# The last convolution tap of the LRU branch, computed by GpSimd instead of ScalarE

## The chip, the cores and the metric

The kernel runs as one program on the 8 cores of one Trainium2 chip. Each core takes half of the rows of one of the four sequences: the core works through the whole sequence where every row is needed (keys, values, the recurrence) and through its own 256 of every 512 rows elsewhere. The cores do not talk to each other. The metric is the device time in microseconds of the slowest core, as the median of several runs.

## The reference, cut to what matters

One hybrid decoder layer. A combined projection gives queries, keys, values, the input xr of a recurrent branch and its gate gr. The change lies in the recurrent branch, in the causal convolution of width 4 that feeds the two gates and the recurrence:

```python
def causal_dwconv(x, w, b):
    K = w.shape[0]
    S = x.shape[1]
    xp = jnp.pad(x, ((0, 0), (K - 1, 0), (0, 0)))
    y = xp[:, 0:S] * w[0]
    for j in range(1, K):
        y = y + xp[:, j:j + S] * w[j]
    return y + b

    # in rg_lru(xb, ...), xb being the output of the convolution:
    r = jax.nn.sigmoid(jnp.einsum('bshi,hij->bshj', xh, w_a).reshape(B, S, LRU_WIDTH) + b_a)
    i = jax.nn.sigmoid(jnp.einsum('bshi,hij->bshj', xh, w_x).reshape(B, S, LRU_WIDTH) + b_x)
    log_a = -LRU_C * r.astype(jnp.float32) * jax.nn.softplus(-lam.astype(jnp.float32))
    a = jnp.exp(log_a)
    u = jnp.sqrt(-jnp.expm1(2.0 * log_a)) * (i * xb).astype(jnp.float32)
```

The tap w[3], which multiplies the row itself, and the bias b are the part that the change moves. Block-sparse attention, the output projection and the gated feed-forward layer with its own convolution follow in phases 2 and 3, which the change does not touch.

## The kernel before

There are three phases, each a block in which every engine runs its own list of instructions in a fixed order, with semaphores between them. Phase 1 (to some 750 us) is the projection and the recurrence, phase 2 (to some 1850 us) the attention, phase 3 the rest.

Phase 1 works on 16 tiles of 512 rows (index p). The projected features lie on the 128 partitions, in 4 chunks (index c) of 128x512. For each tile TensorE makes, in this order: keys K (4 matrices), queries Q, the recurrent input X (4), values V0 and V1, the gates R0 and R1, V2, V3, R2, R3, the block scores, G and I (the other gate), and between them the transposes of the normalised input rows of the next tile (line 330, PT). All these matrices go through a ring of five PSUM banks (RING); before a bank is used again TensorE waits until the engine that empties it is through, by the table `emptied`.

What happens to X of tile p:

- ScalarE (`xevac`) copies chunk c from PSUM to XR (line 556, 128x512 f32, behind a halo of 3 columns) and makes the last tap with the bias, XC = X * w[3] + b, from the same PSUM bank (line 557). Ahead of the first chunk it waits until the halo of XR is saved (xl_ok) and until the input gate of the tile before has read XC (ix_ok).
- VectorE (`conv2`) adds the three other taps to XC, from XR, six instructions for each pair of chunks (line 814): tap 2 of c and of c+1, then tap 1, then tap 0. Both inputs lie in SBUF. Between the two pairs it moves the first pair of transposed tiles of the next tile out of PSUM (line 779), and behind the second it saves the halo (line 822) and copies V2 and V3 out of PSUM (line 828).
- GpSimd (`to_bf16`) casts the finished XC to XCb (line 1039), which the gate matrices on TensorE read (line 376); for tiles 1 to 3 a product of 128x1024 (line 1049) stands between the casts of chunks 1 and 2.

Ahead of the convolution VectorE does, for the tile before, the input gate (line 838, reads XC), the choice of blocks, the product with the root (line 843) and four scans (line 855), with the key and query products (lines 789 and 800) in between. ScalarE does the squares and logarithms that the norms need, the root (lines 585 and 589), the row sums of squares for the tile after the next (line 503), V0 and V1 (line 563), and the tanh and exp of the gates. GpSimd's list for a tile is: save two columns of HT (line 1033), the two block means of the keys (line 1028), four casts, four squares (line 1043).

Of the kernel before, what the change touches and what calls it, by code (L numbers as in the profile page):

```python
# [9 lines left out]
AF = mybir.ActivationFunctionType  # L10
ALU = mybir.AluOpType
# [32 lines left out]
def build():  # L44
# [42 lines left out]
    out = nc.dram_tensor("out", [4096, D], F32, kind="ExternalOutput").ap()  # L87
# [9 lines left out]
    with contextlib.ExitStack() as top:  # L97
        def sem(name):
            return top.enter_context(nc.semaphore(name))
# [18 lines left out]
        X = [sbWI("X%d" % i, [128, 4, D]) for i in range(2)]  # L118
# [3 lines left out]
        CW = sbWI("CW", [128, 4, 4]); CB = sbWI("CB", [128, 4]); CLH = sbWI("CLH", [128, 4])  # L122
# [5 lines left out]
        with contextlib.ExitStack() as s1:  # L128
# [20 lines left out]
            XR = XRC[:, 0:2060].rearrange("p (c n) -> p c n", c=4)  # L149
            XC = XRC[:, 2060:4108].rearrange("p (c n) -> p c n", c=4)  # L150
            GT = sb("GT", [128, 4, 2048])
            R, I, AA, H = [GT[:, k, :].rearrange("p (c n) -> p c n", c=4) for k in range(4)]
# [26 lines left out]
            consts = ((LBA[:], lba), (LBX[:], lbx), (LAM[:], lam), (BDO[:], bdones), (WAF, wabd), (WXF, wxbd), (ONB[:], onesb),  # L179
                      (CW[:], cw), (CB[:], cb), (GQ[:], gq), (GK[:], gk), (FLG[:], flag), (PBT[:], pastb),  # L180
                      (TRI[:], tri), (MKH[:], mkh), (N2G[:], n2g), (MIXG[:], mixg))
# [13 lines left out]
            kt_ok = sem("kt_ok"); qt_ok = sem("qt_ok")  # L195
# [20 lines left out]
            order = [("K", 0), ("K", 1), ("K", 2), ("K", 3), ("Q", 0), ("Q", 1), ("X", 0), ("X", 1), ("X", 2), ("X", 3),  # L216
                     ("V", 0), ("V", 1), ("R", 0), ("R", 1), ("V", 2), ("V", 3), ("R", 2), ("R", 3),
                     ("G", 0), ("I", 0), ("I", 1), ("G", 1), ("I", 2), ("I", 3)]
            emptied = {"K": (kt_ok, 4), "Q": (qt_ok, 2), "X": (xt_ok, 4), "V": (v_ev, 2), "R": (r_ev, 4), "I": (i_ev, 4), "G": (g_ev, 2)}

            def slot(kind, p, c):
                return p * len(order) + order.index((kind, c))

            def bank(kind, p, c):
                return RING[slot(kind, p, c) % 5]
# [9 lines left out]
            with nc.Block() as block:  # L235
# [255 lines left out]
                def _(e):  # L491
# [59 lines left out]
                    def xevac(p, c):  # L551
                        e.wait_ge(x_mm, 4 * p + c + 1)
                        if c == 0 and p >= 1:
                            e.wait_ge(xl_ok, p)
                            e.wait_ge(ix_ok, p)
                        e.activation(out=XR[:, c, 3:515], in_=bank("X", p, c)[:], func=AF.Copy).then_inc(xr_ok, 1)
                        e.activation(out=XC[:, c, :], in_=bank("X", p, c)[:], func=AF.Identity, scale=CW[:, c, 3:4], bias=CB[:, c:c + 1]).then_inc(xt_ok, 1)

                    def vevac(p, t):
                        e.wait_ge(v_mm, 4 * p + t + 1)  # L560
# [70 lines left out]
                    for p in range(NP):  # L631
                        nxt = p + 1 < NP
                        if p == 0:
# [14 lines left out]
                            qln(0, 0)  # L648
                            qexp(0, 0)
                            xevac(0, 0)  # L650
                            qln(0, 1)
                            qexp(0, 1)
                            stats(1, 0)
                            stats(1, 1)
                            xevac(0, 1)
                            stats(1, 2)
                            stats(1, 3)
                            rstd(1)
                            xevac(0, 2)
                            norm(1, 0)  # L660
                            norm(1, 1)
# [353 lines left out]
                @block.gpsimd  # L1015
                def _(e):
                    o = Steps(e, p1_pool)
                    o.need(o.put(e.memset(KM[:], 0.0)))

                    def means(p):  # L1020
                        e.wait_ge(kt_ok, 4 * p + 4)
                        if p >= 1:
                            e.wait_ge(km_ok, 2 * p)
                        for s in range(2):
                            rows = slice(64 * s, 64 * s + 64)
                            if p >= 1 and s == 0:
                                e.wait_ge(gs_mm, p)
                            e.tensor_scalar(out=KM[rows, :, s, 2 * p:2 * p + 2], in0=KMF[p % 2][rows, :, :], scalar1=1.0 / 256, scalar2=None, op0=ALU.mult).then_inc(km_ok, 1)
                            e.wait_ge(km_ok, 2 * p + s + 1)

                    def keep_halo(p):
                        e.wait_ge(ht_ev, 4 * p + 4)
                        e.tensor_copy(HH[:, :, 2 * p:2 * p + 2], HT[p % 2][:, :, 254:256]).then_inc(hh_ok, 1)

                    def to_bf16(p, c):
                        e.wait_ge(xc_ok, 4 * p + c + 1)
                        if c == 0 and p >= 1:
                            e.wait_ge(i_mm, 4 * p)
                        e.tensor_copy(XCb[:, c, :], XC[:, c, :]).then_inc(xb_ok, 1)

                    def asquare(p, c):
                        e.wait_ge(a_ok, 4 * p + c + 1)
                        e.tensor_tensor(out=R[:, c, :], in0=AA[:, c, :], in1=AA[:, c, :], op=ALU.mult).then_inc(a2_ok, 1)

                    def scaled(p, n):
                        e.wait_ge(rs_ok, p + 1)
                        if p >= 1:
                            e.wait_ge(lr_out, 16 * p)
                        e.tensor_tensor(out=LRN[:, :, 0:n], in0=T1[:, :, 0:n], in1=RS[:, 0:n].unsqueeze(1).to_broadcast([128, 4, n]), op=ALU.mult).then_inc(lrn_ok, 1)

                    for p in range(NP):
                        keep_halo(p)
                        means(p)
                        to_bf16(p, 0)
                        to_bf16(p, 1)
                        if 1 <= p <= NL:
                            scaled(p - 1, 256)
                        to_bf16(p, 2)
                        to_bf16(p, 3)
                        for c in range(4):  # L1060
                            asquare(p, c)
                    scaled(NL, NH)
# [945 lines left out]
```

## Time and profile before

| | us |
|---|---|
| median of 3 runs (lowest 3028.02, highest 3110.15) | 3028.26 |
| profiled execution, its own time | 3022.78 |
| span of its slowest core (core 1) | 3021.2 |
| spans of the 8 cores | 3009.5 to 3021.2 |
| busy on the slowest core: PE, ACT, DVE, POOL | 2680.2, 2270.6, 1701.0, 563.3 |

The profile names the engines PE (TensorE matmuls), PEld (its weight loads), DVE (VectorE), ACT (ScalarE), POOL (GpSimd) and SP. The part that matters here is the left end of the 40 slices, 75.5 us each, whose digits are the busy share in tenths:

```profile
PE   5778888885599999999999996999999999999998
DVE  2788888886133333122111132777777777777776
ACT  1889999995499989999999995555555555555554
POOL 0222222221010001111000010222222222222222
```

Phase 1 fills the first nine to ten slices. In them ScalarE is the busiest engine by its digits, TensorE and VectorE come next, and GpSimd is mostly idle.

### The profile page before, as it was taken

How to read it: one execution, taken by the hardware profiler on the slowest of the kernel's cores; microseconds unless marked ns; L12 is line 12 of the kernel's file. 1: busy time of each engine (PE TensorE's matmuls, PEld its weight loads, DVE VectorE, ACT ScalarE, POOL GpSimd, SP SyncE). 2: the span in 40 equal slices, each digit the busy share in tenths (PEclk: the TensorE clock that was granted, in tenths of full speed). 3: DMA queues.
4: the chain of work that ended last, by engine and by line, in shares of the span. 5: the costliest groups of instructions: out<-in, count | busy, mean ns of one | idle time of the engine just before them, and what ended most of it. 6: DMA issues, size and time to landing. Idle time of an engine off the chain costs nothing. (4 is left out here: it accounts for less than half of the span.)

```text
span 3021.2 us, 76363 instructions; the slowest of 8 cores (3009.5 to 3021.2 us)
## 1 busy us (share of the span) xinstructions
PE 2680.2 (89%) x26151; PEld 1795.4 (59%) x26151; DVE 1701.0 (56%) x4124; ACT 2270.6 (75%) x3364; POOL 563.3 (19%) x702
## 2 busy tenths in 40 slices
PE   5778888885599999999999996999999999999998
PEld 2444454443366666666666663666666666666676
DVE  2788888886133333122111132777777777777776
ACT  1889999995499989999999995555555555555554
POOL 0222222221010001111000010222222222222222
PEclk8999999997699999999999997999999999999999
DMA  9423333321624144452202123111111211111100
GB/s 280 128 88 119 111 109 116 121 92 54 144 86 95 58 106 123 103 145 80 48 11 48 37 95 107 40 50 50 50 50 60 65 60 50 50 50 51 42 16 29
DMA packets 170517, 243.10 MB, mean 80 GB/s; under 512 B 12320, under 2 KB 134816, under 8 KB 168800
## 3 DMA queue, kind: packets, MB, share of 16 engines
q1 hardware_dynamic: 163344, 228.82, 25.9%
q0 software_dynamic: 4352, 8.46, 1.0%
q8 instruction: 222, 3.64, 0.5%
q10 hardware_dynamic: 2448, 0.94, 0.2%
q14 instruction: 151, 1.24, 0.1%
HBM read 175.39 MB, written 62.80 MB: 79 GB/s over the span
## 5 line engine op out<-in xcount | busy, mean ns | idle before, releaser
L1290 ACT ACTIVATE PP<-SB 128x1024 bf16<-128x1024 f32 (+1 forms) x1104 | 1007.9, 1107 | 54.7 <-PE SB L1231 40.1
L1580 PE MATMUL PU<-HT,WUP 128*128 128x258 bf16 x5632 | 700.3, 274 | 33.9 <-DVE ACC L1795 30.5
L1706 ACT ACTIVATE ACC<-PU,FCB,FCW 128x256 f32<-128x256 f32 x704 | 392.2, 563 | 445.5 <-PE PU L1580 444.8
L1580 PEld LDWEIGHTS PU<-HT,WUP 128*128 128x128 bf16 x5632 | 544.9, 98 | 204.7 <-issue 53.0
L1231 PE MATMUL SB<-HEAD 96*128 96x256 bf16 x4096 | 639.7, 276 | 9.3 <-issue 7.3
L1264 PE MATMUL OB<-HEAD,PP 128*128 128x65 bf16 x8576 | 450.5, 194 | 36.3 <-issue 4.2
L1264 PEld LDWEIGHTS OB<-HEAD,PP 128*128 128x128 bf16 x8576 | 360.4, 98 | 198.9 <-issue 183.9
L1794 DVE SCALAR_TENSOR_TENSOR ACC<-PU,FCW,ACC 128x256 f32<-128x256 f32 x704 | 336.4, 478 | 170.7 <-ACT ACC L1706 169.6
L1912 POOL TENSOR_TENSOR ACTT<-ACC 128x256 bf16<-128x256 f32 x352 | 260.7, 741 | 830.9 <-ACT ACC L1710 830.6
L1317 DVE RECIPROCAL RD<-OB 128x2 f32<-128x2 f32 x128 | 21.7, 170 | 654.4 <-PE OB L1264 653.9
L1795 DVE SCALAR_TENSOR_TENSOR ACC<-PU,FCW,ACC 128x256 f32<-128x256 f32 x704 | 340.2, 483 | 76.0 <-DVE ACC L1794 3.2
L1231 PEld LDWEIGHTS SB<-HEAD 96*128 96x128 bf16 x4096 | 329.2, 98 | 37.5 <-issue 5.8
L1399 POOL DMA_DIRECT2D AT_s<-AO x128 | 108.9, 851 | 927.2 <-DVE AO L1319 907.4
L1590 PE MATMUL PY<-HEAD,ACTT 128*128 128x512 bf16 x1024 | 252.0, 378 | 0.0
L338 PE MATMUL RING<-HT,WIN 128*128 128x512 bf16 x1024 | 237.9, 383 | 0.3 <-DVE WIN L771 0.3
L338 PEld LDWEIGHTS RING<-HT,WIN 128*128 128x128 bf16 x1024 | 100.5, 99 | 118.6 <-issue 5.8
L1590 PEld LDWEIGHTS PY<-HEAD,ACTT 128*128 128x128 bf16 x1024 | 98.4, 97 | 80.5
L1710 ACT ACTIVATE ACC<-ACC 128x256 f32<-128x256 f32 x352 | 143.1, 407 | 0.2
L814 DVE SCALAR_TENSOR_TENSOR XRC<-XRC,CW 128x512 f32<-128x512 f32 x192 | 136.3, 776 | 0.4
L1555 PE MATMUL PW<-WOUT,MIX 128*128 128x512 bf16 x512 | 124.2, 386 | 1.9 <-DVE XD L1773 1.9
L346 PE MATMUL RING<-HT,WIN 128*128 128x256 bf16 x1024 | 124.9, 276 | 0.0
L352 PE MATMUL RING<-WIN,HT 128*128 128x512 bf16 x512 | 119.4, 388 | 0.0
(215 smaller groups left out, 3017.8 us busy)
## 6 DMA issues: line engine op xcount, KB each, us to landing
X<-xs SPq DMA_DIRECT2D x16, 2048.0 KB, 10.8
STG<-w_up SPq DMA_DIRECT2D x22, 1024.0 KB, 5.5
STG<-w_ada SPq DMA_DIRECT2D x16, 1024.0 KB, 6.9
XD<-xs SPq DMA_DIRECT2D x16, 1024.0 KB, 5.1
out<-XD SPq DMA_DIRECT2D x16, 1024.0 KB, 4.9
STG<-w_down SPq DMA_DIRECT2D x11, 1024.0 KB, 5.0
GT<-w_in SPq DMA_DIRECT2D x8, 1024.0 KB, 14.7
KT_s<-KT SPq DMA_DIRECT2D x16, 512.0 KB, 2.9
```

The costliest lines, as they stand in the source:

```text
L338: ins = e.matmul(b[:], lhsT=WIN[:, kc, lo + c * 128:lo + (c + 1) * 128], rhs=HT[p % 2][:, kc, :], start=kc == 0, stop=kc == 7)
L814: ins = e.scalar_tensor_tensor(out=XC[:, c, :], in0=XR[:, c, j:j + 512], scalar=CW[:, c, j:j + 1], in1=XC[:, c, :], op0=ALU.mult, op1=ALU.add)
L1231: ins = e.matmul(s[:, t * 256:(t + 1) * 256], lhsT=KX[hb][0:96, j * 512 + t * 128:j * 512 + (t + 1) * 128], rhs=QX[hb][0:96, qc], start=Tr ...
L1264: ins = e.matmul(ob[:, qh, 0:65], lhsT=PP[n % 4][:, col:col + 128], rhs=vx[:, j * 4 + kt, :], start=False, stop=own_late)
L1290: e.activation(out=PP[n % 4][:, 0:w], in_=SB[n % 3][:, 0:w], func=AF.Exp, scale=0.125).then_inc(p_ok, 1)
L1580: ins = e.matmul(PU[n % 3][:, 0:258], lhsT=WUP[:, kc, lo:lo + 128], rhs=HT3[q % 2][:, kc, :], start=kc == 0, stop=kc == 7)
L1590: ins = e.matmul(PY[t * 2 + nh][:], lhsT=ACTT[n % 8][:, t * 128:(t + 1) * 128], rhs=wdn(m)[:, nh * 512:(nh + 1) * 512], start=m == 0, stop ...
L1706: e.activation(out=ACC[k % 3][:, half, :], in_=PU[n % 3][:, 0:256], func=AF.Identity, scale=FCW[:, mm, 0:1], bias=FCB[:, mm:mm + 1]).then_ ...
L1710: e.activation(out=ACC[k % 3][:, 0, :], in_=ACC[k % 3][:, 0, :], func=AF.Silu).then_inc(si_ok, 1)
L1794: d.need(d.put(e.scalar_tensor_tensor(out=ACC[k % 3][:, half, :], in0=PU[n % 3][:, 1:257], scalar=FCW[:, mm, 1:2], in1=ACC[k % 3][:, half, ...
L1795: e.scalar_tensor_tensor(out=ACC[k % 3][:, half, :], in0=PU[n % 3][:, 2:258], scalar=FCW[:, mm, 2:3], in1=ACC[k % 3][:, half, :], op0=ALU. ...
L1912: e.tensor_tensor(out=ACTT[k % 8][:], in0=ACC[k % 3][:, 0, :], in1=ACC[k % 3][:, 1, :], op=ALU.mult).then_inc(at_ok, 1)
```

## The change

ScalarE no longer makes the last tap. GpSimd makes it from the copied rows XR in SBUF (it multiplies by w[3] and adds b, per partition) in a new function `first_tap`, which it runs for the four chunks of a tile behind `keep_halo` and ahead of `means`. The wait for the input gate of the tile before (ix_ok) goes with it, and a bank of X counts as emptied once it is copied (xr_ok for xt_ok). What VectorE waits for stays as written: xt_ok, now given by GpSimd, and xr_ok.

```diff
-            emptied = {"K": (kt_ok, 4), "Q": (qt_ok, 2), "X": (xt_ok, 4), "V": (v_ev, 2), "R": (r_ev, 4), "I": (i_ev, 4), "G": (g_ev, 2)}
+            emptied = {"K": (kt_ok, 4), "Q": (qt_ok, 2), "X": (xr_ok, 4), "V": (v_ev, 2), "R": (r_ev, 4), "I": (i_ev, 4), "G": (g_ev, 2)}
...
                         e.wait_ge(x_mm, 4 * p + c + 1)
                         if c == 0 and p >= 1:
                             e.wait_ge(xl_ok, p)
-                            e.wait_ge(ix_ok, p)
                         e.activation(out=XR[:, c, 3:515], in_=bank("X", p, c)[:], func=AF.Copy).then_inc(xr_ok, 1)
-                        e.activation(out=XC[:, c, :], in_=bank("X", p, c)[:], func=AF.Identity, scale=CW[:, c, 3:4], bias=CB[:, c:c + 1]).then_inc(xt_ok, 1)
...
+                    def first_tap(p, c):
+                        e.wait_ge(xr_ok, 4 * p + c + 1)
+                        if c == 0 and p >= 1:
+                            e.wait_ge(ix_ok, p)
+                        if p == 0 and c == 0:
+                            e.wait_ge(const_in, 16 * len(consts))
+                        e.tensor_scalar(out=XC[:, c, :], in0=XR[:, c, 3:515], scalar1=CW[:, c, 3:4], scalar2=CB[:, c:c + 1], op0=ALU.mult, op1=ALU.add).then_inc(xt_ok, 1)
+
...
                     for p in range(NP):
                         keep_halo(p)
+                        for c in range(4):
+                            first_tap(p, c)
                         means(p)
                         to_bf16(p, 0)
                         to_bf16(p, 1)
```

The list of GpSimd for one tile from the fifth on, before (HH are the saved columns, KM the key means, EX holds XCb, XRC holds XR and XC, GT the gate tiles; in brackets the semaphores waited for):

```order
L1033 COPY HH<-HT 128x8x2 [waits ht_ev]
L1028 TENSOR_SCALAR KM<-KMF 64x4x2 [waits kt_ok,km_ok,gs_mm]
L1028 TENSOR_SCALAR KM<-KMF 64x4x2 [waits km_ok]
L1039 CAST EX<-XRC 128x512 [waits km_ok,xc_ok,i_mm]
L1039 CAST EX<-XRC 128x512 [waits xc_ok] x3
L1043 TENSOR_TENSOR GT<-GT 128x512 [waits a_ok] x4
```

The same list now:

```order
L1031 COPY HH<-HT 128x8x2 [waits ht_ev]
L1045 TENSOR_SCALAR XRC<-XRC,CW,CB 128x512 [waits xr_ok,ix_ok]
L1045 TENSOR_SCALAR XRC<-XRC,CW,CB 128x512 [waits xr_ok] x3
L1026 TENSOR_SCALAR KM<-KMF 64x4x2 [waits kt_ok,km_ok,gs_mm]
L1026 TENSOR_SCALAR KM<-KMF 64x4x2 [waits km_ok]
L1037 CAST EX<-XRC 128x512 [waits km_ok,xc_ok,i_mm]
L1037 CAST EX<-XRC 128x512 [waits xc_ok] x3
L1049 TENSOR_TENSOR GT<-GT 128x512 [waits a_ok] x4
```

Four instructions of 128x512 came in, and the key means and the casts stand behind them. The list of ScalarE around the X copies, before (SQR and PN belong to the query norm, J and ST to the row sums):

```order
L556 ACTIVATE XRC<-RING 128x512 [waits x_mm,xl_ok,ix_ok]
L557 ACTIVATE XRC<-RING,CB,CW 128x512
L545 ACTIVATE SQR<-PN 128x512 [waits qs_mm,kt_ok]
L549 ACTIVATE SQR<-SQR 128x512 [waits qln_ok]
L556 ACTIVATE XRC<-RING 128x512 [waits x_mm]
L557 ACTIVATE XRC<-RING,CB,CW 128x512
L556 ACTIVATE XRC<-RING 128x512 [waits x_mm]
L557 ACTIVATE XRC<-RING,CB,CW 128x512
L556 ACTIVATE XRC<-RING 128x512 [waits x_mm]
L557 ACTIVATE XRC<-RING,CB,CW 128x512
```

And now:

```order
L555 ACTIVATE XRC<-RING 128x512 [waits x_mm,xl_ok]
L545 ACTIVATE SQR<-PN 128x512 [waits qs_mm,kt_ok]
L549 ACTIVATE SQR<-SQR 128x512 [waits qln_ok]
L555 ACTIVATE XRC<-RING 128x512 [waits x_mm] x3
```

The four instructions that read PSUM a second time are gone, and nothing else moved on ScalarE. The lists of VectorE, TensorE and the DMA queue keep their order.

## Rows read from the trace of the kernel before

**Rows 1.** Busy us (count) of each engine, granted clock, DMA share, in one tile.

```profile
core 1: us, PE busy (x) PEld busy (x) DVE busy (x) ACT busy (x) POOL busy (x), PEclk, DMA share, GB/s
400.97:440.47 39.50, 34.06 (x220) 19.30 (x219) 32.54 (x74) 37.19 (x59) 8.83 (x12) 1.00 0.38 118
```

**Rows 2.** Grouped instructions, 100 to 710 us: count | busy us, mean ns | idle before, releaser.

```profile
L557 ACT ACTIVATE XRC<-RING,CB,CW 128x512 f32<-128x512 f32 x60 | 46.4, 773 | 0.0
L1043 POOL TENSOR_TENSOR GT<-GT 128x512 f32<-128x512 f32 x60 | 61.1, 1039 | 30.2 <-ACT GT L575 30.2
L363 PE MATMUL PN<-KSQ,BDO 128*128 128x512 bf16 x60 | 22.6, 377 | 52.8 <-ACT SQR L536 52.8
```

**Rows 3.** VectorE in order of time: start, us, instructions, idle before.

```profile
402.70 0.98 DVE L779 TENSOR_SCALAR HT<-PT,G,MT 128x512 bf16<-128x512 bf16 x2
410.83 2.29 DVE L838 SCALAR_TENSOR_TENSOR GT<-GT,XRC 128x2048 f32<-128x2048 f32 x1 [2.67 <-ACT GT L581]
418.60 2.29 DVE L843 TENSOR_TENSOR GT<-GT 128x2048 f32<-128x2048 f32 x1 [0.84 <-ACT GT L589]
429.44 1.28 DVE L855 TENSOR_TENSOR_SCAN GT<-GT,HS 128x512 f32<-128x512 f32 x1
431.42 4.06 DVE L814 SCALAR_TENSOR_TENSOR XRC<-XRC,CW 128x512 f32<-128x512 f32 x6
435.39 0.99 DVE L779 TENSOR_SCALAR HT<-PT,G,MT 128x512 bf16<-128x512 bf16 x2
436.30 4.06 DVE L814 SCALAR_TENSOR_TENSOR XRC<-XRC,CW 128x512 f32<-128x512 f32 x6
440.77 1.27 DVE L828 CAST VT<-RING 128x512 bf16<-128x512 f32 x2
```

**Rows 4.** TensorE in order of time, the same tile.

```profile
403.83 0.61 PE L330 MATMUL PT<-IDB,HN 128*128 128x128 bf16 x8 [1.05 <-DVE HT L779]
427.60 5.34 PE L338 MATMUL RING<-HT,WIN 128*128 128x512 bf16 x24
433.23 3.62 PE L352 MATMUL RING<-WIN,HT 128*128 128x512 bf16 x16
436.68 0.59 PE L376 MATMUL RING<-EX,WAB 128*128 128x512 bf16 x2
```

**Rows 5.** ScalarE in order of time, the same tile.

```profile
411.12 0.60 ACT L523 ACTIVATE KSQ<-RING 128x512 bf16<-128x512 f32 x1 [0.46 <-PE RING L338]
416.53 1.89 ACT L589 ACTIVATE GT<-GT 128x2048 f32<-128x2048 f32 x1
428.25 0.77 ACT L557 ACTIVATE XRC<-RING,CB,CW 128x512 f32<-128x512 f32 x1
433.04 0.60 ACT L556 ACTIVATE XRC<-RING 128x512 f32<-128x512 f32 x1 [0.46 <-PE RING L338]
435.27 0.60 ACT L563 ACTIVATE VT<-RING 128x512 bf16<-128x512 f32 x1
```

**Rows 6.** GpSimd in order of time, the same tile.

```profile
435.01 1.50 POOL L1039 CAST EX<-XRC 128x512 bf16<-128x512 f32 x2 [6.05 <-DVE XRC L814]
439.83 1.56 POOL L1039 CAST EX<-XRC 128x512 bf16<-128x512 f32 x2 [3.32 <-DVE XRC L814]
```

**Rows 7.** One instruction's ns (min/median/max) by tile, then the last tile in time.

```profile
L814 DVE SCALAR_TENSOR_TENSOR XRC<-XRC,CW x192: 737/742/2861, 85.8 to 712.2; 128x512 f32<-128x512 f32 x192
L1039 POOL CAST EX<-XRC x64: 607/660/4917, 91.5 to 714.5; 128x512 bf16<-128x512 f32 x64
707.57 5.39 DVE L814 SCALAR_TENSOR_TENSOR XRC<-XRC,CW 128x512 f32<-128x512 f32 x8
708.52 4.92 POOL L1039 CAST EX<-XRC 128x512 bf16<-128x512 f32 x1 [5.71 <-DVE XRC L814]
```

**Rows 8.** GpSimd, then VectorE, in order of time, at 193 us.

```profile
192.70 2.88 POOL L1049 TENSOR_TENSOR LRN<-EX,RS 128x1024 bf16<-128x1024 f32 x1 [0.54 <-ACT RS L603]
193.28 2.85 DVE L814 SCALAR_TENSOR_TENSOR XRC<-XRC,CW 128x512 f32<-128x512 f32 x1
```

## The prediction

> **What bounds the kernel now.** I read the busy times of one steady tile first, then the grouped instructions of the steady stretch of phase 1, then the tile in order of time, engine by engine. The change touches phase 1 alone, some 750 of the 3021.2 us, so what one of its 16 tiles gains or loses decides. A tile takes 39.50 us, of which ScalarE is busy 37.19, TensorE 34.06, VectorE 32.54 and GpSimd 8.83 [rows 1]. By these sums ScalarE looks like the bound, and GpSimd looks free. The order of time says otherwise.
>
> Walk one tile from where VectorE starts the input gate at 410.83. After it VectorE does the block choice and one key half, waits 0.84 us for the square root of ScalarE and starts L843 at 418.60; from there on it is busy without a gap through the scans, the convolution (431.42 to 440.4), the value copies (to 442.0) and the first L779 pair behind them, which ends at about 442.9 (the row at 402.70 is the same place one tile earlier) [rows 3]. TensorE waits for that pair, 1.05 us at 403.83, which is 443.3 in this tile [rows 4]. From there TensorE runs to the first K matrix of the next tile; ScalarE waits for it until 411.12, goes through a square, a table load, the logarithm and the exponential, ends the latter at 418.4 [rows 5], and VectorE goes on with L843 at 418.60. So the tile is a ring: about 25 us of VectorE (418.6 to 443.3), about 8 us of TensorE, about 7.5 us of ScalarE. **None of the four L557 instructions, which the change removes, is in that ring.** They lie between 428.25 and some 434.3, where ScalarE has the last X matrix to wait for: it sits idle before 433.04 [rows 5], because TensorE's three X matrices run until 432.9 [rows 4].
>
> **What goes.** 64 instructions L557 of 0.773 us [rows 2], 3.1 us a tile at most. What they give back: the first three end in the wait at 433.04, and only the fourth brings ScalarE to its next steps up to 0.77 us earlier. There it meets the first value matrix, which TensorE ends at about 435.0 (433.23 and half of 3.62) [rows 4], against a copy that runs at 435.27 [rows 5]: 0.3 us is left, and it is not in the ring. The wait of TensorE for ScalarE in the key sums is 52.8 us in all [rows 2], but it lies at 416 to 425, ahead of the X part. Banks of the ring come free one instruction earlier (xr_ok for xt_ok); TensorE waits for none of them. I cost all this at 0; what hides it is TensorE's row of X and V matrices and VectorE's unbroken row.
>
> **What comes.** 64 tensor_scalar of 128x512 on GpSimd. The trace has no such instruction. Nearest from below: the cast of the same 128x512, one input, 0.607 us at best [rows 7]. Nearest from above: the two-input product L1043 of the same size, 1.039 us [rows 2]. The tap has one input like the cast, but two operations and per-partition scalars, so I take 0.8. The Trainium skill (GPSIMD Engine Reference, section 3.1) gives about 1.8 cycles an element at best, which would be an estimated 0.77 us; the sum does without it. GpSimd is idle some 30 us a tile, so its own 3.2 us cost nothing. The wait for the tile before (ix_ok) moves along and is long over. Two things are not free.
>
> First, the taps feed VectorE. The X copies c0 and c1 would end at 428.4 and 430.1 (c1 half a microsecond earlier than now), so tap 0 and tap 1 end by 431.5 if they run at once, and VectorE, which comes at 431.42 and wants tap 1 at 432.1, does not wait. Copies c2 and c3 end at about 431.9 and 433.6, and tap 2 is wanted at 436.3. This would be on time too.
>
> Second, GpSimd and VectorE get in each other's way. The proof stands in this trace: at 192.70 a product of 128x1024 runs on GpSimd, and the L814 that starts at 193.28 takes 2.85 us in place of 0.74 [rows 7, 8], so 2.11 us are lost on VectorE. The other way round, at 708.52 a cast on GpSimd takes 4.92 us in place of 0.61 or 0.66 (the lowest and the median), because VectorE does eight L814 in a row and the cast gets its turn only behind the last [rows 7]. The Trainium skill says this as a rule (SBUF — State Buffer, section Who interferes with whom): a VectorE instruction with two SBUF inputs and a GpSimd instruction that reads SBUF exclude each other for the whole instruction, and the one that issued first has the port. The first of these rows agrees; in the second the cast came ahead of seven L814 and still lost, so the trace shows a worse case for GpSimd than that rule.
>
> Today the four casts of a tile hardly meet this: casts 0 and 1 run beside the two L779 (435.39 to 436.3), which read PSUM, casts 2 and 3 beside the value copies [rows 3, 6]. The taps are asked for elsewhere: tap 1 beside a scan (429.44 to 430.7), taps 2 and 3 while VectorE does L814 back to back from 431.42 to 435.39. All this VectorE time is in the ring. **Price if they take turns:** half of the 2.11 us, since the tap is half as long, is 1.05 us for a two-input instruction and at 0.8 us of tap about 0.8; twice that for taps 2 and 3 is 1.6. Taps 0 and 1 can hold back the scan and the first L814 by 0 to 0.3 us each, and the two small L1028 stand now behind the taps, inside the row of L814: 0.4 together. **Sum: 2.0 us a tile, 15 tiles: +30 us** (tile 0 waits for ScalarE anyway). Bounds of this case: 0.8 (two taps as long as a cast, 0.2 of each covered) and 2.9 us a tile (1.05 twice, 0.3 twice, 0.2), so +12 to +44.
>
> The profiled execution took 3022.8 us, so it would be 3052.8; the median of the runs before lies 5.5 us higher, and the figure to compare with it is **3058 us**.
>
> **Rivals.**
> *GpSimd is shut out* (slower by about 2%). If a tap loses every turn as the cast at 708.52 did, tap 2 waits until 435.39 and taps 2 and 3 use up the 0.9 us beside the two L779 in which casts 0 and 1 run now. The casts then wait through the second row of L814, until 440.4. The first R gate on TensorE needs cast 0; it runs at 436.68 now [rows 4] and would run at about 441.5, 4.8 us later. TensorE has nothing else to do, the value matrices V2 and V3 stand behind the gate, and VectorE's copies of them stand ahead of the transposed tile that TensorE waits for. Of the 4.8 us some 0.3 is slack: 4.5 us a tile, 14 tiles: +63, thus 3086, against the median 3091. It decides as soon as cast 0 comes more than a microsecond late. For it: 435.39 is the only gap in the row, and the cast of rows 7 lost seven turns. Against it: the product of rows 8 got between two L814. Its own range is +45 to +80.
>
> *ScalarE was the bound after all* (faster). Busy 94% of the tile; if the 3.1 us come off each of 15 tiles, it is -46 us: 2977, against the median 2982. It needs the ring to pass through ScalarE at 428 to 434. Against it: VectorE has no gap from 418.6 to 442.9, while ScalarE itself waits for TensorE at 433.04.
>
> *Nothing happens.* Tap 1 runs beside the query product behind the scan, which reads PSUM, taps 2 and 3 get port time that the L814 leave between them, and the tile stays at 39.5: 3023, against the median 3028. The pitch of the L814, 5.39 us for eight, leaves little between them [rows 7].
>
> **Chances.** Taking turns 0.47, shut out 0.31, nothing 0.15, ScalarE the bound 0.07. Two per cent, about what a measurement of this kernel can tell from no change, are 60.6 us. Taking turns and nothing are within it; of the shut-out case, whose middle is +63, I put 0.26 beyond it and add 0.02 for worse taps; of the ScalarE case 0.02 is beyond 2% on the other side. Faster 0.02, same 0.70, slower 0.28. The likeliest case alone reaches from 3040 to 3073; the range for 8 in 10 takes in most of "nothing" and of the shut-out case: 3020 to 3103.
>
> **What would show it.** The tile from one L822 to the next: 39.5 now, 41.5 by my sum, 44 if shut out, 36.4 if ScalarE bound it. ScalarE's busy time falls by 3.1 us a tile in all cases. Length of the new tensor_scalar: 0.6 to 1.05 when alone. L814: some of the first six of a tile lengthened by 0.5 to 1.0; if none is, and the casts come at 440, it is the shut-out case. TensorE ahead of the first R gate: no wait if they take turns, about 4 us if shut out. The forecast is wrong if the tap alone takes well over 1.1 us, since then VectorE waits at 432.1 too, or if TensorE's wait of 1.05 us shrinks without the tile growing.

## The result

The changed kernel is slower by 1.6%: the ratio of its runs to those of the kernel before is 1.0159 (95% interval 1.0115 to 1.0202), 3073.74 and 3078.61 us against 3028.02 and 3028.26. In its other four runs, of 3184 to 3252 us, the cores of one die had a lower granted clock; the ratio leaves these out, and the profile below is read on core 1, of the undisturbed die, whose span is 3068.8 us against 3021.2 before.

The whole difference is in phase 1. The last halo copy stands at 713.1 us before and at 759.8 now; what follows takes 2308 and 2309 us.

Three tiles of the changed kernel in the view of busy times (to be held against [rows 1]; the stretches run from halo copy to halo copy):

```profile
core 1: us, PE busy (x) PEld busy (x) DVE busy (x) ACT busy (x) POOL busy (x), PEclk, DMA share, GB/s
372.00:416.10 44.10, 37.13 (x220) 20.66 (x219) 33.77 (x74) 35.09 (x55) 14.10 (x16) 0.93 0.36 106
416.10:459.80 43.70, 35.72 (x221) 19.84 (x220) 33.70 (x73) 34.94 (x55) 14.73 (x16) 0.97 0.35 106
459.80:501.90 42.10, 33.46 (x214) 19.17 (x213) 33.70 (x73) 34.36 (x54) 15.48 (x16) 0.98 0.36 110
```

A tile takes 44.1, 43.7 or 42.1 us in place of 39.5. ScalarE is busy about 35 us and not 37.19, GpSimd about 14.7 and not 8.83: the change did what it says. VectorE is busy 1.2 us longer although it has no new instruction, and the granted clock is below 1.00. (In the shortest of the three it is 0.98 only because a fall that lengthens the next tile begins in its last microsecond and a half.)

GpSimd in order of time, the tile of 403 to 416 us (it answers to [rows 6]):

```profile
403.40 0.77 POOL L1045 TENSOR_SCALAR XRC<-XRC,CW,CB 128x512 f32<-128x512 f32 x1 [20.72 <-ACT XRC L555]
405.23 0.77 POOL L1045 TENSOR_SCALAR XRC<-XRC,CW,CB 128x512 f32<-128x512 f32 x1 [1.05 <-ACT XRC L555]
406.95 3.93 POOL L1045 TENSOR_SCALAR XRC<-XRC,CW,CB 128x512 f32<-128x512 f32 x2 [0.95 <-ACT XRC L555]
410.86 0.22 POOL L1026 TENSOR_SCALAR KM<-KMF 64x8 bf16<-64x8 f32 x1
411.24 0.83 POOL L1026 TENSOR_SCALAR KM<-KMF 64x8 bf16<-64x8 f32 x1 [0.16 <-POOL KM L1026]
412.32 1.80 POOL L1037 CAST EX<-XRC 128x512 bf16<-128x512 f32 x2 [0.26 <-POOL KM L1026]
```

VectorE in the same stretch (to be held against [rows 3]):

```profile
406.00 4.41 DVE L812 SCALAR_TENSOR_TENSOR XRC<-XRC,CW 128x512 f32<-128x512 f32 x6
410.33 0.99 DVE L777 TENSOR_SCALAR HT<-PT,G,MT 128x512 bf16<-128x512 bf16 x2
411.24 4.76 DVE L812 SCALAR_TENSOR_TENSOR XRC<-XRC,CW 128x512 f32<-128x512 f32 x6
418.38 0.69 DVE L826 CAST VT<-RING 128x512 bf16<-128x512 f32 x1 [1.88 <-PE RING L352]
420.41 0.69 DVE L826 CAST VT<-RING 128x512 bf16<-128x512 f32 x1 [1.34 <-PE RING L352]
```

TensorE, with its waits (to be held against [rows 4]):

```profile
413.25 0.38 PE L376 MATMUL RING<-EX,WAB 128*128 128x512 bf16 x1 [1.54 <-POOL EX L1037]
414.27 0.38 PE L376 MATMUL RING<-EX,WAB 128*128 128x512 bf16 x1 [0.64 <-POOL EX L1037]
414.93 5.30 PE L352 MATMUL RING<-WIN,HT 128*128 128x512 bf16 x16
422.15 0.61 PE L330 MATMUL PT<-IDB,HN 128*128 128x128 bf16 x8 [1.25 <-DVE HT L777]
```

The busy view of the stretch behind these waits, granted clock third from the end:

```profile
415.00:418.50 3.50, 3.50 (x12) 1.27 (x10) 1.52 (x4) 3.49 (x7) 1.85 (x3) 0.54 0.03 7
418.50:421.00 2.50, 2.40 (x18) 1.13 (x16) 1.16 (x2) 0.72 (x2) 1.75 (x2) 0.96 0.00 0
```

Read together they tell the tile. Taps 0 and 1 take 0.77 us and are there when VectorE wants them. Taps 2 and 3 are asked for while VectorE does L812 back to back; together they take 3.93 us where two plain ones take 1.54. Three L812 pass before tap 2 gets in, the one in flight when it is asked for and two that start later; the next one, held up by it, takes 1.09 us in place of 0.74. They are through at 410.86, and only then the two small L1026 begin, beside the L777 pair, in the gap of VectorE's row that casts 0 and 1 had before. The second of them meets the next row of L812 and waits (0.83 us), and the casts follow at 412.32. TensorE, which wants cast 0 behind V1, waits 1.54 us and again 0.64 us (in most of the other steady tiles 1.84 and 0.64). Behind the wait its matrices V2 and V3 take 5.30 us for 16 products in place of 3.62 [rows 4], since the granted clock is 0.54 on the mean in that stretch, so at the lower of its two levels (1.2 of 2.4 GHz) for nearly all of it. VectorE's value copies stand behind V2 and V3, so VectorE, which had no gap here before, is idle for 1.88 and 1.34 us ahead of the two L826. The pair of transposed tiles stands behind the copies: TensorE gets it at 422.15, 6.0 us after the halo copy, where it was 2.9 before (400.97 and 403.83) [rows 1, 4].

The length of single instructions, by tile (compare [rows 7]):

```profile
L812 DVE SCALAR_TENSOR_TENSOR XRC<-XRC,CW x192: 733/747/2842, 82.9 to 759.0; 128x512 f32<-128x512 f32 x192
L1045 POOL TENSOR_SCALAR XRC<-XRC,CW,CB x64: 763/966/4156, 80.9 to 752.8; 128x512 f32<-128x512 f32 x64
```

### The profile page after: what moved, and what is told of

Its sections match the earlier page's. It is cut to its first block and busy times, and to the rows that moved or that the text cites. A ratio compares the mean times of both kernels' runs of the same rounds, so it can differ in the third digit from the quotient of the medians.

```text
span 3225.5 us, 76222 instructions; the slowest of 8 cores (3057.4 to 3225.5 us)
## 1 busy us (share of the span) xinstructions
PE 2855.6 (89%) x25945; PEld 1887.7 (59%) x26151; DVE 1736.3 (54%) x4124; ACT 2234.9 (69%) x3300; POOL 654.3 (20%) x766
## 5 line engine op out<-in xcount | busy, mean ns | idle before, releaser
L1588 PE MATMUL PU<-HT,WUP 128*128 128x258 bf16 x5632 | 804.2, 305 | 12.2 <-DVE ACC L1803 10.5
L1588 PEld LDWEIGHTS PU<-HT,WUP 128*128 128x128 bf16 x5632 | 608.8, 108 | 236.3 <-issue 118.4
L1598 PE MATMUL PY<-HEAD,ACTT 128*128 128x512 bf16 x944 | 286.1, 433 | 6.9
L338 PE MATMUL RING<-HT,WIN 128*128 128x512 bf16 x1007 | 231.3, 380 | 0.5 <-DVE WIN L769 0.3
L1598 PEld LDWEIGHTS PY<-HEAD,ACTT 128*128 128x128 bf16 x1024 | 109.3, 108 | 104.4 <-issue 92.1
L1045 POOL TENSOR_SCALAR XRC<-XRC,CW,CB 128x512 f32<-128x512 f32 x64 | 96.0, 1504 | 352.1 <-ACT XRC L555 352.1
L812 DVE SCALAR_TENSOR_TENSOR XRC<-XRC,CW 128x512 f32<-128x512 f32 x192 | 150.4, 849 | 0.4
L1563 PE MATMUL PW<-WOUT,MIX 128*128 128x512 bf16 x481 | 140.6, 438 | 5.0 <-DVE XD L1781 1.9
L352 PE MATMUL RING<-WIN,HT 128*128 128x512 bf16 x497 | 131.2, 423 | 0.2
```

What stands on the lines that cost most here:

```text
L338: ins = e.matmul(b[:], lhsT=WIN[:, kc, lo + c * 128:lo + (c + 1) * 128], rhs=HT[p % 2][:, kc, :], start=kc == 0, stop=kc == 7)
L812: ins = e.scalar_tensor_tensor(out=XC[:, c, :], in0=XR[:, c, j:j + 512], scalar=CW[:, c, j:j + 1], in1=XC[:, c, :], op0=ALU.mult, op1=ALU.add)
L1563: ins = e.matmul(PW[:], lhsT=MIX[:, kc, t * 128:(t + 1) * 128], rhs=WOUT[:, kc, nh * 512:(nh + 1) * 512], start=kc == 0, stop=kc == 7)
L1588: ins = e.matmul(PU[n % 3][:, 0:258], lhsT=WUP[:, kc, lo:lo + 128], rhs=HT3[q % 2][:, kc, :], start=kc == 0, stop=kc == 7)
L1598: ins = e.matmul(PY[t * 2 + nh][:], lhsT=ACTT[n % 8][:, t * 128:(t + 1) * 128], rhs=wdn(m)[:, nh * 512:(nh + 1) * 512], start=m == 0, stop ...
```

## The experiments

The numbers under "tile" are distances between halo copies, the mean of ten steady tiles (from the fifth halo copy to the fifteenth) over cores 0 to 3 of the profiled execution. The ratio is to the kernel before, measured on the same chip.

| kernel | tile, us | ratio and 95% interval |
|---|---|---|
| before | 39.36 | 1 |
| changed | 43.29 | 1.0159 [1.0115, 1.0202] |
| no tap at all | 39.37 | 0.9989 [0.9957, 1.0020] |
| spare taps on GpSimd | 41.52 | 1.0086 [1.0062, 1.0110] |
| memsets in place of the spare taps | 45.89 | 1.0266 [1.0242, 1.0291] |
| memsets, key means first | 39.28 | 0.9995 [0.9982, 1.0008] |
| taps 0 and 1 on GpSimd | 39.41 | 1.0003 [0.9990, 1.0015] |
| taps 2 and 3 on GpSimd | 43.35 | two runs only, lowest 3083.4 us |
| changed, with filler on TensorE | 42.21 | 1.0106 [1.0070, 1.0143] |
| changed, key means first | 40.49 | 1.0033 [1.0018, 1.0048] |
| before, pair ahead of the value copies | 38.46 | 0.9965 [0.9951, 0.9979] |
| taps 0 and 1, pair ahead | 38.49 | 0.9961 [0.9947, 0.9975] |
| changed, means first, pair ahead | 39.44 | 0.9994 [0.9985, 1.0004] |

### Is ScalarE's relief worth anything? No tap at all

```diff
-                        e.activation(out=XC[:, c, :], in_=bank("X", p, c)[:], func=AF.Identity, scale=CW[:, c, 3:4], bias=CB[:, c:c + 1]).then_inc(xt_ok, 1)
...
-                                ins = e.scalar_tensor_tensor(out=XC[:, c, :], in0=XR[:, c, j:j + 512], scalar=CW[:, c, j:j + 1], in1=XC[:, c, :], op0=ALU.mult, op1=ALU.add)
+                                ins = e.scalar_tensor_tensor(out=XC[:, c, :], in0=XR[:, c, j:j + 512], scalar=CW[:, c, j:j + 1], in1=XR[:, c, 3:515] if j == 2 else XC[:, c, :], op0=ALU.mult, op1=ALU.add)
```

> Nobody makes the last tap: ScalarE's L557 is gone, GpSimd gets nothing, and the first of the three VectorE taps takes XR in place of XC as its second input (same length of instruction), so the factor w[3] and the bias are left out. Theory (the ring VectorE - TensorE - ScalarE does not pass through L557): tiles stay at 39.3 to 39.5 us, total within 6 us of the kernel before, about 3022 to 3028. Rival (ScalarE was the bound and its relief is real, but eaten up by GpSimd in the changed kernel): up to 3.1 us less for each of 15 tiles, 36.4 us a tile, some 2980.

The steady tile is the same to 0.01 us, and the ratio holds 1. The busy view of 410 us of the steady stretch, without the tap:

```profile
290.00:700.00 410.00, 355.36 (x2262) 201.24 (x2260) 339.33 (x775) 358.67 (x554) 88.60 (x112) 1.00 0.35 110
```

And of the kernel before:

```profile
290.00:700.00 410.00, 354.26 (x2263) 200.61 (x2262) 337.32 (x768) 382.91 (x593) 87.61 (x110) 1.00 0.34 109
```

ScalarE is busy 358.67 us and not 382.91, 24 us less in ten tiles, and the steady tile is no shorter. The rival falls. (Ahead of the steady stretch, where a tile has more work, something is gained: the fifth halo copy comes 4 us earlier, on the mean of cores 0 to 3.)

### Is it the way X copy, tap, VectorE, or the meeting of the two engines? Spare taps

```diff
+                    def spare_tap(p, c):
+                        e.wait_ge(xr_ok, 4 * p + c + 1)
...
+                        e.tensor_scalar(out=SPR[:, c % 2, :], in0=XR[:, c, 3:515], scalar1=CW[:, c, 3:4], scalar2=CB[:, c:c + 1], op0=ALU.mult, op1=ALU.add).then_inc(sp_ok, 1)
...
+                        for c in range(4):
+                            spare_tap(p, c)
                         means(p)
```

> The kernel before, ScalarE keeps its tap; GpSimd makes the same four tensor_scalar from XR at the same place of its list, into a scratch tile that nobody reads. VectorE does not depend on them except at the halo copy. Theory (GpSimd and VectorE exclude each other at SBUF, the taps lose turns, the casts come late and so the R gates): nearly the whole loss of the changed kernel, tiles of 42 to 44 us, total +35 to +55 us. Rival (the loss is the longer way X copy - tap - VectorE): tiles stay within 0.3 us of 39.4, total within 6 us.

GpSimd in one tile:

```profile
405.26 0.77 POOL L1051 TENSOR_SCALAR KP<-XRC,CW,CB 128x512 f32<-128x512 f32 x1 [1.45 <-ACT XRC L557]
406.46 3.81 POOL L1051 TENSOR_SCALAR KP<-XRC,CW,CB 128x512 f32<-128x512 f32 x2 [0.42 <-ACT XRC L557]
410.24 0.65 POOL L1031 TENSOR_SCALAR KM<-KMF 64x8 bf16<-64x8 f32 x1
411.54 1.63 POOL L1042 CAST EX<-XRC 128x512 bf16<-128x512 f32 x2 [0.25 <-POOL KM L1031]
```

TensorE in the same tile:

```profile
412.30 0.38 PE L377 MATMUL RING<-EX,WAB 128*128 128x512 bf16 x1 [1.14 <-POOL EX L1042]
413.31 0.38 PE L377 MATMUL RING<-EX,WAB 128*128 128x512 bf16 x1 [0.64 <-POOL EX L1042]
```

VectorE needs nothing of these taps but that they are over at the halo copy, and yet the tile is 2.2 us longer, with the same picture: two taps in 3.81 us, the casts late, TensorE waiting 1.14 and 0.64 us. So the meeting of the engines makes more than half of the loss, not the longer way. The number fell short of the expected 42 to 44: in nine of the ten steady tiles of core 1 this kernel has no fall of the clock, and the casts come somewhat earlier in relation to V1.

### Does only reading matter? Memsets

```diff
-                        e.tensor_scalar(out=SPR[:, c % 2, :], in0=XR[:, c, 3:515], scalar1=CW[:, c, 3:4], scalar2=CB[:, c:c + 1], op0=ALU.mult, op1=ALU.add).then_inc(sp_ok, 1)
+                        e.memset(SPR[:, c % 2, :], 0.0).then_inc(sp_ok, 1)
```

> As the kernel with spare taps, but the four instructions are memsets of the same 128x512 tile: GpSimd is occupied at the same place and writes as much, but reads nothing from SBUF. Theory (it is GpSimd's reading beside VectorE instructions with two SBUF inputs that excludes): the memsets run in their plain time beside the L814, the casts keep their place in the gap at L779, tile 39.3 to 40.0 us, total within 10 us. Rival (only the place in GpSimd's list counts, or any GpSimd access to SBUF excludes): as with the spare taps, 42 to 44 us.

This is the worst of all, +80 us, and the theory's number failed. The memsets by their tile:

```profile
L1051 POOL MEMSET KP<- x64: 524/525/911, 82.3 to 784.8; 128x512 f32 x64
```

GpSimd in order of time:

```profile
418.47 0.53 POOL L1051 MEMSET KP<- 128x512 f32 x1 [0.67 <-ACT XRC L557]
420.20 0.53 POOL L1051 MEMSET KP<- 128x512 f32 x1 [1.20 <-ACT XRC L557]
420.69 1.25 POOL L1031 TENSOR_SCALAR KM<-KMF 64x8 bf16<-64x8 f32 x1
422.10 0.23 POOL L1031 TENSOR_SCALAR KM<-KMF 64x8 bf16<-64x8 f32 x1 [0.16 <-POOL KM L1031]
422.59 5.73 POOL L1042 CAST EX<-XRC 128x512 bf16<-128x512 f32 x3 [0.25 <-POOL KM L1031]
```

VectorE in the same tile:

```profile
421.78 0.99 DVE L780 TENSOR_SCALAR HT<-PT,G,MT 128x512 bf16<-128x512 bf16 x2
422.69 4.05 DVE L816 SCALAR_TENSOR_TENSOR XRC<-XRC,CW 128x512 f32<-128x512 f32 x6
```

TensorE in the same tile:

```profile
427.35 0.38 PE L377 MATMUL RING<-EX,WAB 128*128 128x512 bf16 x1 [4.12 <-POOL EX L1042]
```

The memsets themselves take 0.525 us in the midst of VectorE's L816 (the convolution taps, in this kernel's lines), by their median, 0.911 at most. But they follow ScalarE's copies, the last ends at 420.7, and the small L1031 behind it falls into the row and waits until 421.95. The cast is asked for at 422.59, still beside the last L780 and 0.1 us before the first L816 of the second row starts; it gets no turn in the whole row and ends at 427.2. TensorE waits 4.12 us. That is the shut-out rival of the prediction, complete, brought about by two instructions of 0.2 us in the wrong place. The next experiment takes this cause away:

```diff
+                        means(p)
                         for c in range(4):
                             spare_tap(p, c)
-                        means(p)
```

> The kernel with four memsets on GpSimd in place of the taps (ScalarE keeps the tap), with the key means ahead of the memsets. In the run before, the memsets themselves took 0.525 us beside L814 in flight and none of these was longer, but the first key mean behind them waited 1.25 us and cast 0 4.6 us. Theory (a GpSimd instruction that only writes does not exclude; the loss of that run came from the means and the cast, which read, being asked for at bad moments): the tile is back at 39.3 to 39.6 us, total within 6 us of the kernel before. Rival (GpSimd's writing costs VectorE or the casts too): 41 us or more.

GpSimd in order of time:

```profile
429.41 0.53 POOL L1051 MEMSET KP<- 128x512 f32 x1 [1.18 <-ACT XRC L557]
432.33 0.53 POOL L1051 MEMSET KP<- 128x512 f32 x1 [1.20 <-ACT XRC L557]
433.52 1.49 POOL L1042 CAST EX<-XRC 128x512 bf16<-128x512 f32 x2 [0.66 <-DVE XRC L816]
```

39.28 us and a ratio of 1: four memsets beside the same VectorE instructions cost nothing once nothing that reads is pushed into the row. The Trainium skill (SBUF — State Buffer, section Who interferes with whom) says that a VectorE instruction with two SBUF inputs contends with a GpSimd instruction that reads SBUF, not with one that only writes; the trace agrees, 0.525 us for the memset in the midst of L816 against 2.25 us and more for tap 2.

### Which taps cost? Two halves

In both kernels the other two taps stay on ScalarE, from PSUM, with a semaphore of their own (xa_ok). For taps 0 and 1 on GpSimd the main lines are:

```diff
+                        if c in (2, 3):
+                            if c == 2 and p >= 1:
+                                e.wait_ge(ix_ok, p)
+                            e.activation(out=XC[:, c, :], in_=bank("X", p, c)[:], func=AF.Identity, scale=CW[:, c, 3:4], bias=CB[:, c:c + 1]).then_inc(xa_ok, 1)
...
-                        for c in range(4):
+                        for c in (0, 1):
                             first_tap(p, c)
```

> GpSimd makes the taps of chunks 0 and 1 only, ScalarE those of chunks 2 and 3 from PSUM as before. Theory (taps 0 and 1 run beside the query products and small copies, ahead of the row of L814, and only taps 2 and 3 meet that row): tile 39.3 to 40.0 us, total -3 to +10 us. Rival (each tap costs its share): half of the loss, +24 us, 40.9 us a tile.

> GpSimd makes the taps of chunks 2 and 3 only, ScalarE those of 0 and 1 from PSUM. Theory (the loss comes from taps 2 and 3, which are asked for inside the first row of L814): the tile is 41.3 us or more, total at least +30 us. Rival (the loss needs all four, since four taps make GpSimd's list too long): below 40.5 us a tile, total below +18 us.

The taps by their tile, 0 and 1 on GpSimd:

```profile
L1054 POOL TENSOR_SCALAR XRC<-XRC,CW,CB x32: 765/948/1268, 82.2 to 702.4; 128x512 f32<-128x512 f32 x32
```

And 2 and 3 on GpSimd:

```profile
L1054 POOL TENSOR_SCALAR XRC<-XRC,CW,CB x32: 759/1917/3963, 94.1 to 756.9; 128x512 f32<-128x512 f32 x32
```

Taps 0 and 1 alone: median 0.948 us against 0.765 at best (each is asked for while VectorE is in one instruction, tap 1 in a scan, and gets in behind it), tile 39.41, nothing lost. Taps 2 and 3 alone: median 1.917, tile 43.35, the whole loss of the steady tile. It is not the number of instructions on GpSimd but the moment at which they are asked for.

### Where the loss splits: the clock, and the key means

```diff
+                        if kind == "R" and c < 2 and p >= 1:
+                            for _ in range(7 if c == 0 else 2):
+                                e.matmul(b[:], lhsT=W[:, c, :], rhs=HT[p % 2][:, c, :], start=True, stop=True)
                         e.wait_ge(xb_ok, 4 * p + c + 1)
```

> The changed kernel, and TensorE does seven matrix products of 512 columns ahead of its wait for the first cast, two ahead of the second; they go into the bank that the gate then overwrites, some 1.9 us of work in a wait of 1.5 and 0.6 us. In the changed kernel some tiles of the steady stretch have a granted clock of half for 3.4 us behind that wait, and these tiles take 43.7 to 44.1 us in place of 42.1. Theory (the idle time of TensorE makes the clock fall): no such stretch from tile 4 on, all tiles near 42.1 to 42.4, 8 to 14 us less than the changed kernel. Rival (the two lengths come from the order in which GpSimd and VectorE get their turns): the tiles of 43.7 stay, no gain, or 0.3 us a tile lost to the filler.

The busy view of the steady stretch, changed kernel:

```profile
290.00:710.00 420.00, 343.55 (x2116) 192.98 (x2117) 324.83 (x713) 339.65 (x524) 137.19 (x140) 0.97 0.34 104
```

And with the filler:

```profile
290.00:700.00 410.00, 349.77 (x2192) 196.09 (x2190) 328.81 (x718) 337.68 (x521) 140.64 (x143) 1.00 0.37 107
```

With TensorE busy for most of the wait (0.33 and 0.21 us of it are left in most tiles of core 1), the clock stays at 1.00, and 36 of the 40 steady tiles of cores 0 to 3 take 42.1 to 42.4 us; the two lengths of the changed kernel are gone. By the ratios the filler gives back 16 us, a little more than the 8 to 14 expected. The fall of the clock is worth 43.29 - 42.21 = 1.1 us a tile, and it needs the idle time of TensorE. That is not all it needs: the changed kernel has these waits in every steady tile, but only six or seven of the ten on a core are of the long kind, and no run shows what picks them.

```diff
+                        means(p)
                         for c in range(4):
                             first_tap(p, c)
-                        means(p)
```

> The changed kernel with the two small key means (L1026) ahead of the four taps in GpSimd's list, where they stood before (they can run at 427, ahead of the first X copy). Theory (the small means behind tap 3 take the gap at L777 from the casts): cast 0 comes in the gap, the wait of TensorE ahead of the first R gate goes below 0.3 us, no stretch of half clock in the steady tiles; what stays is the time that the taps take from the L812, 0.7 to 1.5 us a tile. Tile 40.2 to 41.2 us, total +12 to +28 us against the kernel before. Rival (the taps alone make the casts late): the tile stays at 42 or more.

GpSimd, one tile:

```profile
478.46 3.94 POOL L1045 TENSOR_SCALAR XRC<-XRC,CW,CB 128x512 f32<-128x512 f32 x2 [0.42 <-ACT XRC L555]
482.35 1.61 POOL L1037 CAST EX<-XRC 128x512 bf16<-128x512 f32 x2
```

VectorE:

```profile
475.81 1.66 DVE L853 TENSOR_TENSOR_SCAN GT<-GT,HS 128x512 f32<-128x512 f32 x1
478.17 4.77 DVE L812 SCALAR_TENSOR_TENSOR XRC<-XRC,CW 128x512 f32<-128x512 f32 x6
483.77 4.05 DVE L812 SCALAR_TENSOR_TENSOR XRC<-XRC,CW 128x512 f32<-128x512 f32 x6
```

TensorE:

```profile
483.56 0.38 PE L376 MATMUL RING<-EX,WAB 128*128 128x512 bf16 x1 [0.34 <-POOL EX L1037]
```

Cast 0 now follows tap 3 directly and comes at about 483.4. TensorE waits 0.34 us and not 1.54; the clock of core 1 does not fall in the steady tiles. The total, +10 us by the ratio, is a little under the +12 to +28 expected. What is left is 40.49 - 39.36 = 1.1 us a tile, and it is in VectorE's first row: 4.77 us for six L812 in place of 4.06 [rows 3], two turns given away at 0.35 us each, and the scan ahead of it, which takes 1.66 us in place of 1.28 [rows 3], a third. The second row has its 4.05 us back.

### A shorter ring

```diff
-                        vevac(p, 2)
-                        vevac(p, 3)
                         if nxt:
                             ht_evac(p + 1, 1)
+                        vevac(p, 2)
+                        vevac(p, 3)
+                        if nxt:
                             ht_evac(p + 1, 2)
```

> The kernel before, and VectorE moves the second pair of transposed tiles out of PSUM (L779) ahead of its two value copies (L828), in place of behind them; TensorE waits 1.05 us a tile for exactly this pair. Theory (the ring runs over VectorE's convolution and value copies to this pair): the wait of TensorE at the third transpose round goes from 1.05 to below 0.1 us, tile 38.2 to 38.7 us, total -8 to -16 us. Rival (another part of the ring takes over at once): tile above 39.0, no difference.

> Taps of chunks 0 and 1 on GpSimd, 2 and 3 on ScalarE, with the same move of VectorE's pair. Theory (ScalarE is off the ring here too): the same tile as the kernel with the move alone, within 0.2 us. Rival (with VectorE's part of the ring shorter, ScalarE is next, and 1.5 us less on it now pay): 0.3 to 1.0 us a tile faster than the move alone, total -5 to -15 us beyond it.

> All four taps on GpSimd, the key means ahead of them, and the move of VectorE's pair. Theory: the three L812 that lose a turn to GpSimd cost 1.05 us a tile in VectorE's row, and the move gives 0.8 to 1.0 back: tile 39.4 to 39.8 us, total -3 to +10 us against the kernel before, slower than the move alone. Rival (with four taps less on ScalarE the whole relief pays once VectorE's row is shorter): below 38.5 us a tile.

TensorE of the kernel before with the pair moved:

```profile
434.58 0.61 PE L330 MATMUL PT<-IDB,HN 128*128 128x128 bf16 x8
```

The wait of TensorE at the third transpose round is gone (no bracket at 434.58, against 1.05 us at 403.83 in [rows 4]), the tile is 38.46 us, and the kernel is 0.35% faster than the one before, interval clear of 1. This is the ring of the prediction, cut by 0.9 us at the place where it said that it runs. (Its parts, given there as about 25, 8 and 7.5 us, are 24.7, 7.3 and 7.5 by its own rows, which is the tile of 39.5.) With taps 0 and 1 on GpSimd beside it the tile is the same, 38.49: ScalarE is not next. Its ratio, 0.9961, is the lowest of the study, but not apart from 0.9965. With all four taps the tile is 39.44, one microsecond above the move alone: the price of the meeting stays.

## Why the prediction was right, and where not

The forecast was 3058 us, +30, from 3020 to 3103; measured is +1.6% or some +48 us, about 3076, inside the range, between the forecast case and the shut-out case. It lies above the +12 to +44 of the forecast case and is inside only because the range was drawn to take in the shut-out case too. The direction and the ring were right; that the number came so close was in part luck, as the steps show:

- *The removal is worth nothing, since the ring does not pass through L557.* Shown: no tap at all gives 39.37 us; and the ring itself is shown by the kernel that shortens it. ScalarE's busy time fell by 24 us in some ten tiles and not by 3.1 us in each, as its instructions overlap a little.
- *The tap takes 0.8 us.* It takes 0.763 to 0.77 alone. The estimate from the Trainium skill (GPSIMD Engine Reference, section 3.1) was 0.77, and the trace agrees.
- *Taps 0 and 1 cost little, taps 2 and 3 nearly all.* Shown by the two halves.
- *If they take turns, VectorE loses 0.8 us for each of taps 2 and 3, 1.6 us a tile.* Missed in kind and in size. VectorE loses 0.35 us for a turn, less than half of what was worked out by halving the 2.11 us of the two-input product [rows 8]; and tap 2 does not take the next turn but lets three L812 pass first. The right picture is half of each case: GpSimd waits as in [rows 7], then gets in. (In [rows 7] the cast lost six turns and not seven: of the eight L814 two had begun when it was asked for.) A turn costs 0.35, and the changed kernel gives up one in the first row and two in the second, some 1.1 us of VectorE's time. But behind the second row VectorE waits for V2 and V3 in any case, in every steady tile, so only the turn of the first row is sure to lengthen the tile.
- *The small L1028 behind the taps, inside a term of 0.4 us.* This is the step that failed. They take the gap at L777 and push the casts into the second row; putting them ahead brings 43.29 to 40.49. Of these 2.8 us, 1.7 go with the late casts and 1.1 with the clock (42.21 with filler; the split takes the filler to cost nothing).
- *TensorE ahead of the first R gate: no wait if they take turns, 4 us if shut out.* It was 1.54 to 1.84 and 0.64. The point given for the shut-out case (cast 0 more than a microsecond late) was passed: cast 0 ends at 413.1 us, 1.9 behind the start of the second row at 411.24, where before both casts were through 0.2 us behind that start [rows 3, 6]. But the casts then won their turns, so that 4.5 us did not come; they did in the kernel with memsets, where the forecast of that rival, 44 us a tile, was even too low (45.89, clock included).
- *The fall of the clock.* It was not in the prediction at all.

So the sum of 2.0 us a tile is half of the 3.9 measured: one of its terms was twice too large, and two were missing. Taken away one after the other, the clock is worth 1.1 us (43.29 to 42.21), the late casts 1.7 (42.21 to 40.49), and 1.1 are left (40.49 to 39.36), which in that last kernel are turns. This is the split in the order of the experiments; in the changed kernel itself these parts overlap, since VectorE's waits for V2 and V3 hide two of its three turns. Ten tiles of the 15 carry +39 of the +47 us.

What stays open is what decides which engine gets the next turn. Tap 2 let three L812 pass in most steady tiles (2.25 to 2.55 us), five in one tile of core 1 (4.03 us), and the cast of the memset kernel the whole row; the casts of the changed kernel got in right behind the L812 in flight. No run here varied the moment of asking in small steps.

## What to carry to other kernels

An engine that is 94% busy need not be the bound: walk the ring of one tile and count which instructions lie in it before moving any. Work moved to GpSimd is cheap only where VectorE is not doing instructions with two SBUF inputs back to back; look at the moment at which it will be asked for, and at every small instruction that it pushes back in GpSimd's list, since two of 0.2 us a tile in the wrong place cost 80 us here. And price a wait of TensorE with what its clock may lose behind it.

## What the runs showed of the hardware

- A GpSimd instruction of 128x512 that gets in between two VectorE instructions of that size with two SBUF inputs costs VectorE 0.35 us (1.09 against 0.74), although it takes 0.61 to 0.77 us itself; the two-input product of 128x1024 cost 2.11 us.
- GpSimd does not get the next turn for having asked first: a tap waited for the L812 in flight and two that started after it was asked for, a cast for six that started after it. The Trainium skill (SBUF — State Buffer, section Who interferes with whom) says that the order of issue decides who blocks; for the instruction in flight the traces agree, for those that start later they don't (4.6 us for a cast of 0.61 us, asked for 0.1 us ahead of the first of the six).
- A memset of 128x512 on GpSimd takes 0.525 us also in the midst of VectorE instructions with two SBUF inputs, and holds none of them up. Only where one was asked for beside the tensor_scalar of line 836 did it take 0.8 to 0.9.
- Where TensorE waited 1.5 to 1.8 us and then 0.64 us in a tile of 42 us, six or seven of ten steady tiles were of the long kind, 43 us and more; in the one shown the granted clock was 0.54 on the mean of the 3.5 us behind the wait. With nine filler products in the wait it stayed at 1.00.
